# Projection 14, the gates of the attention values and the product of gates and y in another order

**Profile.** How to read it: one execution, slowest core, us unless ns; L and a number is a source line. 1 busy time by engine, 2 the same in 40 slices (tenths; PEclk the granted TensorE clock), 3 DMA queues, 4 the chain that set the end, 5 groups by cost and what they waited for, 6 DMA issues and landing times. The chain is left out here.

```text
span 495.9 us, 5948 instructions; the slowest of 8 cores (482.4 to 495.9 us)
## 1 busy us (share of the span) xinstructions
PE 420.5 (85%) x2115; PEld 231.8 (47%) x2115; DVE 366.5 (74%) x594; ACT 254.0 (51%) x413; POOL 173.7 (35%) x173
## 2 busy tenths in 40 slices
PE   0298899988799999978849999899897997598994
PEld 0143344433355555544514474655585584144441
DVE  0466657999796879596899898895956978849552
ACT  2776669887844442432304556528124756837221
POOL 0001304641174263276859999280000033300000
PEclk9998999999999999997959999999768959699999
DMA  7989798755556322200079136242312324400051
GB/s 201 334 279 304 174 341 289 236 173 171 171 202 203 104 86 85 85 23 21 21 203 155 16 57 200 25 72 86 127 23 43 65 42 169 171 1 1 0 180 75
DMA packets 25333, 64.64 MB, mean 130 GB/s; under 512 B 14280, under 2 KB 16136, under 8 KB 19528
## 3 DMA queue, kind: packets, MB, share of 16 engines
q1 hardware_dynamic: 25304, 64.26, 44.8%
HBM read 58.20 MB, written 4.61 MB: 127 GB/s over the span
## 5 line engine op out<-in xcount | busy, mean ns | idle before, releaser
L881 PE MATMUL past_acc<-all_weights 128*128 128x512 f16 x448 | 137.2, 392 | 11.1 <-ACT past_u L449 5.9
L881 PE MATMUL past_acc<-all_weights,past_ring_lo 128*128 128x512 f16 x224 | 85.0, 385 | 0.0
L1230 PE MATMUL own_acc<-all_weights 128*128 128x512 f16 x312 | 71.8, 389 | 7.6 <-PEq L270 7.2
L881 PEld LDWEIGHTS past_acc<-all_weights 128*128 128x128 f16 x448 | 44.8, 102 | 65.2 <-issue 13.0
L250 ACT ACTIVATE all_weights<-all_weights,all_gain_scaled 128x256 f16<-128x256 f32 (+1 forms) x64 | 31.9, 529 | 54.5 <-DVE all_weights L258 27.9
L258 DVE SCALAR_TENSOR_TENSOR all_weights<-all_weights,all_gain_scaled 128x256 f16<-128x256 f32 (+1 forms) x64 | 52.4, 865 | 6.9 <-ACT all_weights L250 6.7
L1230 PEld LDWEIGHTS own_acc<-all_weights 128*128 128x128 f16 x312 | 30.9, 101 | 45.3 <-issue 12.0
L424 ACT ACTIVATE past_tok<-past_tok 128x1024 f32<-128x1024 f32 x32 | 33.4, 1045 | 12.2 <-DMA past_tok<-in_x_tok 12.2
L881 PEld LDWEIGHTS past_acc<-all_weights,past_ring_lo 128*128 128x128 f16 x224 | 22.1, 99 | 27.2 <-issue 1.3
L1891 POOL TENSOR_TENSOR own_toeplitz<-own_toeplitz,own_m 128x1024 f32<-128x1024 f32 x4 | 8.0, 2007 | 74.9 <-DVE own_m L1700 74.9
L891 PE MATMUL past_v_ps<-past_u,past_powers 128*128 128x224 f32 x128 | 29.1, 362 | 5.4 <-DVE past_tok L690 5.3
(11 more groups left out here) (280 smaller groups left out, 829.3 us busy)
## 6 DMA issues: line engine op xcount, KB each, us to landing
past_tok<-in_x_tok SPq DMA_DIRECT2D x16, 1024.0 KB, 8.2
past_raw_two<-in_x_t SPq DMA_DIRECT2D x11, 1024.0 KB, 7.1
all_weights<-in_w SPq DMA_DIRECT2D x9, 1024.0 KB, 6.9
all_weights<-in_x_t SPq DMA_DIRECT2D x5, 1024.0 KB, 6.0
past_u<-rows SPq DMA_DIRECT2D x4, 768.0 KB, 8.8
all_weights<-in_w_out SPq DMA_DIRECT2D x1, 2560.0 KB, 9.9
own_cos<-in_x_own SPq DMA_DIRECT2D x4, 512.0 KB, 8.1
out<-own_sin SPq DMA_DIRECT2D x8, 256.0 KB, 2.1
```

The source lines that it names most:

```text
L881: last = nc.tensor.matmul(acc[:, t % 2, :], x[:, b % 2, k, at], w[:, k, :], start=m == 0, stop=m == len(steps) - 1)
L1230: last = nc.tensor.matmul(out, w[:, k, c0:c0 + P], x[:, k, :], start=m == 0, stop=m == last_step)
```

**Old kernel.**

| what | value |
|---|---|
| median of 2 runs (498.5 and 505.61) | 502.05 us |
| the profiled execution: time, span of its slowest core | 497.9 us, 495.9 us |
| spans of the 8 cores | 482.4 to 495.9 us |
| busy: PE, DVE, ACT, POOL | 420.5, 366.5, 254.0, 173.7 us |
| 420 to 440 us: PE, DVE, ACT busy of 20 us; granted clock | 13.26, 12.96, 12.11 us; 0.74 |
| 440 to 460 us: PE, DVE, ACT busy of 20 us; granted clock | 17.68, 17.55, 14.20 us; 1.00 |

**Reference program.**

```python
z = _rmsnorm(h, norm_g[l]) @ w_in[l]
u, g_ssm, q, k, v, g_attn = jnp.split(z, SPLITS, axis=-1)
y_ssm = _s5_branch(u, ...) * jax.nn.silu(g_ssm)      # ends: y = gelu(y); y * sigmoid(y @ glu_w + glu_b)
y_attn = _swa_branch(q, k, v, sinks, rel_bias) * jax.nn.silu(g_attn)
h = h + jnp.concatenate([y_ssm, y_attn], axis=-1) @ w_out[l]
return _rmsnorm(h, final_norm_g)
```

**Patch.** On TensorE, projection 14 goes in one piece between scores 1 and scores 2, outputs 3 go behind scores 2, values 2 go before gate unit 0, and values 3 behind it. On ScalarE the SiLU copy of projection 14 goes behind exponent 0. On VectorE the maximum of the last attention gate is taken with the other three, the four gates of values are spread over the stretch, and the product of `gate_ssm` and y, so far GpSimd's, stands behind the last of them.

```diff
@@ TensorE
                 scores(1)
+                project(14)
+                scores(2)
                 outputs(3)
-                scores(2)
                 turn_weights(0)
                 scores(3)
-                project(14, 0)
                 turn_weights(1)
-                project(14, 1)
                 values(0)
                 ...
                 nc.tensor.matmul(y_top_ps, self.cst[:, ONES:ONES + P], y_lone, start=True, stop=True).then_inc(y_all_ready, 1)
+                values(2)
                 gate_unit(0)
+                values(3)
                 pe.wait_ge(top_ready, 2)
                 nc.tensor.matmul(bound_ps, self.cst[:, ONES:ONES + P], self.lone[:, :, :].rearrange("p n x -> p (n x)"),
                                  start=True, stop=True).then_inc(all_ready, 1)
                 gate_unit(1)
-                values(2)
-                values(3)
@@ ScalarE
                 exponent(0)
+                move(14)
+                exponent(1)
                 move_y(3)
-                exponent(1)
                 exponent(2)
                 ...
                     y_half(c)
-                move(14)
@@ VectorE
-                for n in range(3):
+                for n in range(4):
                     measure_attn_gate(n)
                 ...
                                                                apply_absolute_value=True))
+                gate(0)
                 move_weights(2)
                 ...
                 nc.vector.tensor_tensor(y_top[:, 5:6], y_top[:, 4:5], g_top[:, 4:5], MUL).then_inc(y_unscaled, 1)
+                gate(1)
                 for n in range(4):
                     v.wait_ge(y_hi_ready, n + 1)
                 ...
                 c.link(nc.vector.tensor_reduce(bound[:, 2:3], y_most[:, :], AX, ALU.max))
-                measure_attn_gate(3)
                 nc.vector.tensor_reduce(bound[:, 1:2], attn_most[:, :], AX, ALU.max).then_inc(top_ready, 1)
                 ...
                 last.then_inc(top_ready, 1)
-                for n in range(4):
-                    gate(n)
+                gate(2)
                 v.wait_ge(all_ready, 1)
                 ...
                 self.power_and_scale(c, [top[:, x:x + 1] for x in range(5)], scale_ready)
+                gate(3)
+                nc.vector.tensor_tensor(self.gate_ssm[:, :, :], self.gate_ssm[:, :, :], y, MUL).then_inc(y_gated, 1)
@@ GpSimd
                 norm(3)
-                g.wait_ge(moved, len(uses))
-                g.wait_ge(y_ready, 4)
-                nc.gpsimd.tensor_tensor(self.gate_ssm[:, :, :], self.gate_ssm[:, :, :], y, MUL).then_inc(y_gated, 1)
```

**Outcome.** Change in run time: -1.2%.

| | before | changed |
|---|---|---|
| median | 500.3 us (10 runs, 497.89 to 512.78) | 492.4 us (11 runs, 489.61 to 496.13) |
| changed over before | | 0.9882, 95% interval 0.9835 to 0.9929 |
| the profiled execution: time, span of its slowest core | 497.9 us, 495.9 us | 491.44 us, 489.6 us |
| spans of the 8 cores | 482.4 to 495.9 us | 477.6 to 489.6 us |
| busy: PE, DVE, ACT, POOL | 420.5, 366.5, 254.0, 173.7 us | 416.0, 365.1, 255.1, 167.7 us |

A forecast was written before the change was run, and what follows sets the result against it. The start of the output projection, at 447.71 us, was taken to bound the kernel. Gains of 0 to 1 us and 6 us, about 6.5 us, made 497.9 us into 491.4 us; given run spread, 492.5 us, between 486 and 499 us.

The forecast's parts named there:

- this part: Stretch up to y's maximum, with projection 14 ahead of the last outputs: a gain of 0 to 1 us.
- Their copy: Copy of the last outputs, done at 399.5 us: about 4 us later, still in time for the GELU at 414.35 us.
- The bound's matmul: After VectorE's diagonal products, with GpSimd's product moved behind the scale and the copy off the path: 2 to 3 us sooner.
- The scale is ready about 9 us sooner: Bound's maximum no longer behind gate unit 1, values 2 and 3 and their gates; 6 us counted as reaching the output projection.
- the second part: From the diagonal products to the output projection: product moved to VectorE, bound's maximum freed; 6 us of gain counted.
- The way to be slower that was named: TensorE loses its clock around the moved outputs, y lands late, VectorE's queue adds 3 us: about 506 us.

**Why the prediction was right in its total.**

The total was right: 492.5 us forecast, 492.4 us measured, and 6.5 us of gain forecast, where the ratio of the times gives 5.9 us (1.18% of 500.3 us) and the mean of the cores 6.2 us, from the scan's last product on TensorE to the start of the output projection. The main cause is one that the prediction named. The bound is a maximum from which the scale of the output projection's input is found; VectorE reduces it from the result of a small matmul on TensorE. That reduction no longer stands behind gate unit 1 of the GLU, the attention's values 2 and 3 and their gates: from the bound's matmul to its reduction the mean went from 8.09 to 0.95 us. With only the order of values and gates put back, the kernel took 0.9953 of the time before (0.9916 to 0.9989), beside 0.9864 (0.9805 to 0.9923) for the changed kernel on the same chip, and in the mean of the cores 6.1 us were lost again up to the end of the kernel.

Not every step held.

- *"I put this part at a gain of 0 to 1 us"*, of the stretch up to the maximum of y: missed. In the mean of the cores it takes 29.17 us from the scan's last product on TensorE, not 26.97, a loss of 2.2 us. The step failed because it was read on one core. That core was one of three whose TensorE ran at half its clock there. Windows of core 1 before the change (time, TensorE's busy time and matmuls, granted clock, busy share and GB/s of the DMA):

```profile
392.00:396.00 4.00, 3.07 (x24) 0.88 0.38 112
396.00:400.00 4.00, 4.00 (x20) 0.50 0.00 0
400.00:404.00 4.00, 4.00 (x22) 0.50 0.48 64
```

  The same windows of core 0 before the change:

```profile
392.00:396.00 4.00, 4.00 (x39) 1.00 0.00 0
396.00:400.00 4.00, 3.02 (x29) 1.00 0.46 60
400.00:404.00 4.00, 4.00 (x25) 1.00 0.27 71
```

  And of core 7 with the change:

```profile
392.00:396.00 4.00, 4.00 (x27) 1.00 0.02 4
396.00:400.00 4.00, 4.00 (x20) 1.00 0.00 0
400.00:404.00 4.00, 4.00 (x39) 1.00 0.00 0
```

  0.50 is 1.2 GHz, 1.00 is 2.4 GHz. Core 1's TensorE had waited 0.93 us for the scan's last state ahead of outputs 3 (the scan's last output matmuls), and during these its clock fell; in the changed kernel projection 14 follows without a gap and the clock holds there. That the wait is the cause is not shown. So cores 1, 3 and 5 went from 30.6, 29.0 and 29.0 us to 29.2 us. On cores 0, 4, 6 and 7 the clock had been full, and TensorE had time to spare: by core 0's chain of waits their 25.3 us were set by VectorE's softening of the scores and ScalarE's exponents, and projection 14 ran in the gaps. In front of scores 2 its 5.35 us delay that whole chain: on core 0 VectorE takes up the last scores 15.86 us after the scan's last product, not 13.01 us. From there y's maximum comes another 1.0 us later, behind one more gate maximum (0.70 us) and the first gate of values (0.76 us) on VectorE. So these cores take 29.2 us too.
- *"Their copy ... about 4 us later, but ... a store and reload of an estimated 8 us still fits"*: the copy came 5.8 us later in the mean (13.34 us after the scan's last product, not 7.58), and on the slowest core the store and reload took 9.1 us. ScalarE waited 1.05 us for y's reload there ahead of the GELU. That cost next to nothing: VectorE was busy with other work meanwhile, and y's maximum comes 29.2 us after the scan's last product on that core as on the others.
- *"The bound's matmul can come 2 to 3 us sooner"*: 3.3 us, from 8.05 to 4.78 us behind gate unit 0. The diagonal products are rid of GpSimd. Before the change the first of the three took 3.68 us and ended 0.09 us behind GpSimd's product of `gate_ssm` and y. With only that product put back on GpSimd, where the early copy starts it sooner, another diagonal product, that of y's maximum, took 3.63 us instead of 0.29 and ended 0.08 us behind it. The Trainium skill, page "SBUF — State Buffer", section "SBUF: two separate sides", says that GpSimd's operations and some of VectorE's take a shared pair of ports as an exclusive lock for the whole instruction, and that the other engine's operation is blocked meanwhile. This trace agrees: GpSimd's product ended at 423.57 us, the diagonal product at 423.65 us.
- *"The scale is ready about 9 us sooner. Not all of that reaches the projection: ... I count 6 us there"*: mis-sized low. The reduction comes 10.4 us sooner after gate unit 0 (3.3 + 7.1), and 2.0 us are given back behind it, since gate 3, GpSimd's former product (2.20 us in the chain), the gate units and the weights' scale still stand there. That product itself is not what costs: with it alone back on GpSimd this stretch took 9.28 us, not 9.56. In all the second part gave 8.4 us, not 6.
- The two misses, 2.2 us lost instead of 0 to 1 us won, and 8.4 us instead of 6, offset each other. That forecast and measurement agree to 0.1 us is luck; the total was better than its parts.
- The way to be slower that was named, TensorE losing its clock around the moved outputs, did not come: during the moved outputs the clock was 1.00 on all eight cores (before the change 0.66 to 0.67 on three, 1.00 on five). Nor was a better clock the main gain: on the four cores whose clock had been full or nearly so up to y's maximum, the way from the scan's last product to the output projection, 52.7 to 54.3 us before, took 47.7 to 49.4 us, and from the output projection to the end it takes 48.3 us in both. It has a share in the mean, as the three cores with the low clock gained 8.2 to 10.6 us.
- Moving projection 14 and its copy alone gave nothing: 0.9977 of the time before (0.9904 to 1.0051). With projection 14 and outputs 3 back in their old places, its copy behind the last exponent and all the rest as changed, the kernel took 0.9739 (0.9656 to 0.9823). What the later order needs of projection 14 is that its copy and the last gate's maximum come early; a copy behind the last exponent did that as well.

**What to carry to other kernels.**

Where an in-order engine makes a small reduction that others wait for, look at what stands ahead of it in its program: here four gates and, through them, matrix products that the reduction never needed cost 7.1 us. Cost a move on a fast core and on a slow one: work that fills an engine's gaps at one clock stands in the critical path at another, or the reverse. When an operation of GpSimd is released earlier, check which operations of VectorE it will now run beside.

**What the runs showed of the hardware.**

- While GpSimd multiplied two tensors of 128x2048 (4.50 us), VectorE's 128x128 diagonal product (a tensor times one value per partition) stood until it ended (3.63 us instead of 0.29). The maximum over 128x512 just ahead of it lay within the same GpSimd product too and kept its pace (0.69 us, as the maxima ahead of GpSimd's start).
- TensorE's clock fell to half during outputs 3 on each of five cores, three before the change and two in the kernel with projection 14 put back, and on all five TensorE had waited 0.93 us just ahead of them. On the eleven other cores of these two runs, ten without a wait and one with 0.73 us, it stayed at 1.00. The wait goes with the fall; no run shows that it is the cause.
- How long TensorE stands idle did not by itself decide its pace after it. Ahead of the output projection it was idle for 2.32 us on all cores of the kernel before; the first six matmuls then took 1.46 us on seven cores and 2.72 us on one. With the order of values and gates put back it was idle for about 3.63 us on all; the first six took 2.72 us on five cores, 1.80 and 1.82 us on two, whose next six took 2.76 and 2.77 us, and 1.46 us on one. This made the output projection up to its end 1.6 us longer in the mean there, and 2.7 to 3.0 us longer on the three cores hit most (50.8 to 51.1 us, not 48.1).
